# A routing table summed by matmuls, a gate applied at eviction, and token sums that start from the residual

**Trace summary.** How to read it: one execution, slowest core, us unless ns; L and a number is a source line. 1 busy time by engine, 2 the same in 40 slices (tenths; PEclk the granted TensorE clock), 3 DMA queues, 4 the chain that set the end, 5 groups by cost and what they waited for, 6 DMA issues and landing times.

```text
span 1746.9 us, 21512 instructions
## 1 busy us (share of the span) xinstructions
PE 1531.0 (88%) x6357; PEld 888.0 (51%) x6358; DVE 642.2 (37%) x990; ACT 491.8 (28%) x633; POOL 329.7 (19%) x298
## 2 busy tenths in 40 slices
PE   5999899897999899999999898569878999889981
PEld 2555566553445688874788785223323333333330
DVE  1121255752212466653677554501111222212224
ACT  3433113113211212201331022033333444344431
POOL 0000044610001243330001200512211222222220
PEclk7999999898999999999999998889989999999995
DMA  8210102003121100002656604288999899998823
GB/s 322 77 49 24 48 0 97 0 1 123 54 73 55 54 12 13 7 1 84 241 201 235 248 37 169 82 358 304 378 377 385 312 360 333 397 393 261 323 36 148
DMA packets 47980, 291.37 MB, mean 167 GB/s; under 512 B 11311, under 2 KB 14327, under 8 KB 25272
## 3 DMA queue, kind: packets, MB, share of 16 engines
q1 hardware_dynamic: 31384, 259.03, 37.7%
q0 software_dynamic: 13648, 27.44, 6.6%
q10 hardware_dynamic: 2896, 4.20, 0.8%
HBM read 280.06 MB, written 29.97 MB: 177 GB/s over the span
## 4 chain that ended last, share of the span: by engine, by line
PE 39%; DMA 9%; DVE 5%; issue 3%; SPq 2%; ACT 1%; POOL 1%; ACTq 0%; DVEq 0%; POOLq 0%
PE ps L1179 12%; PE ps L1022 8%; PE ps L1197 6%; DMA arena<-in_w_down 5%; PE ps L1677 3%; DMA arena<-in_w_gu 2%; PE ps L1025 2%; PE ps L1170 1%; SPq L1329 1%; PE ps L1691 1%; PE ps L903 1%; PE ps L1711 1%; DMA arena<-in_w_in 1%; PE ps L987 1%; PE ps L1189 1%
## 5 line engine op out<-in xcount | busy, mean ns | idle before, releaser
L1179 PE MATMUL ps<-arena 128*64 x656 | 301.2, 614 | 28.2 <-ACT arena L1219 25.3
L1182 PE MATMUL ps<-arena 128*64 128x512 f32 x656 | 301.2, 614 | 0.0
L578 PE MATMUL ps<-arena 128*128 128x512 f32 (+1 forms) x736 | 296.3, 559 | 1.9 <-ACTq L541 1.9
L1211 ACT COPY arena<-arena 128x2048 f32 x82 | 155.0, 1899 | 341.5 <-PE ps L1182 194.4
L578 PEld LDWEIGHTS ps<-arena 128*128 128x128 f32 x736 | 140.5, 194 | 142.0 <-issue 136.3
L1179 PEld LDWEIGHTS ps<-arena 128*64 128x64 f32 x656 | 91.9, 142 | 223.7 <-issue 221.8
L1197 PE MATMUL ps<-arena 128*64 x328 | 152.3, 608 | 29.6 <-issue 29.6
L1199 PE MATMUL ps<-arena 128*64 128x512 f32 x328 | 152.5, 609 | 0.0
L1506 POOL DMA_INDIRECT token_outputs<-arena x41 | 68.1, 1660 | 389.5 <-DVE arena L2220 220.3
L903 PE MATMUL ps<-arena 128*128 128x256 f32 x512 | 120.1, 395 | 9.7 <-DVE arena L940 9.7
L903 PEld LDWEIGHTS ps<-arena 128*128 128x128 f32 x512 | 101.0, 199 | 28.3 <-DVE arena L940 9.3
(11 more groups left out here) (318 smaller groups left out, 2309.5 us busy)
## 6 DMA issues: line engine op xcount, KB each, us to landing
arena<-in_w_gu SPq DMA_DIRECT2D x53, 2048.0 KB, 12.0
arena<-in_w_down SPq DMA_DIRECT2D x53, 1024.0 KB, 12.5
arena<-in_w_in SPq DMA_DIRECT2D x30, 1024.0 KB, 4.8
arena<-in_ada SPq DMA_DIRECT2D x24, 1024.0 KB, 4.8
arena<-in_w_hy_out SPq DMA_DIRECT2D x4, 1024.0 KB, 4.8
arena<-in_w_ssm_out SPq DMA_DIRECT2D x4, 1024.0 KB, 4.9
arena<-in_w_o SPq DMA_DIRECT2D x4, 1024.0 KB, 6.0
arena<-token_outputs SPq DMA_DIRECT2D x8, 512.0 KB, 7.4
```

What stands on the lines that cost most here:

```text
L578: mm = nc.tensor.matmul(bank(g % 4)[:, 0:n], ring[:, item % RING, k, c * P:(c + 1) * P], hT[:, k, t0:t0 + n], start=(k == 0), stop=(k == K ...
L1179: nc.tensor.matmul(bank(u)[0:HB, :], xgT[:, u, k, 0:HB], arena[:, bass.ds(off + (ring_at + k * 2 * DE), 2 * DE)], start=(k == 0), stop=(k ...
L1182: mm = nc.tensor.matmul(bank(u)[HB:P, :], xgT[:, u, k, HB:P], gu_b[:, k, :], start=(k == 0), stop=(k == KD - 1))
L1211: return nc.scalar.copy(gu_b.rearrange("p k n -> p (k n)")[:, half * n:(half + 1) * n], arena[:, bass.ds(off + (ring_at + half * n), n)])
```

**Old kernel.**

| what | value |
|---|---|
| median of 3 runs | 1741.15 us (1740.21 to 1750.91) |
| profiled execution: its time / its span | 1748.74 us / 1746.9 us |
| PE, DVE, ACT, POOL busy | 1531.0, 642.2, 491.8, 329.7 us |
| DMA busy share, 1195 to 1240 us / 1240 to 1300 us | 1.00 / 0.97 |
| DMA busy share, 1300 to 1400 / 1400 to 1500 / 1500 to 1600 us | 0.93 / 0.96 / 0.94 |
| weight loads of experts | 53 of 2048 KB and 53 of 1024 KB |

**Task.**

```python
xf = h.reshape(512, 1024)                     # h = modulated rmsnorm of x1
scores = sigmoid(xf @ router_w)               # 64 experts
idx = top 6 of (scores + bias) within the best 4 of 8 groups
w = take(scores, idx); w = w / sum(w) * 2.5
for each block of rows of one expert e:
    y = (silu(xf[tok] @ e_gate[e]) * (xf[tok] @ e_up[e])) @ e_down[e]
    acc[tok] += y * wt[:, None]
shared = (silu(xf @ sh_gate) * (xf @ sh_up)) @ sh_down
x = x1 + gate * (acc + shared)
out = rmsnorm(x) * final_g
```

**Modification.** The slot table isn't written to DRAM any more: DVE compares each pair's row and block with a row of numbers, and PE sums the products of these markers with token numbers and weights in one PSUM bank. The ranks are formed after the first shared product instead of the third. The gate is multiplied where PSUM is evicted, both halves on DVE. The token sums in DRAM start from residual plus gated shared output. SyncE loads the third slots' experts in another order and at another signal, and PE reads two table entries at another place of its loop.

```diff
+        def slots_pe(pe, t):
+            pe.wait_ge(s_mark, t + 1)
+            for k in range(TOPK):
+                mm = nc.tensor.matmul(bank(7)[:, 0:2 * NBLK], row_mark[:, t % 2, k, :],
+                                      slot_parts[:, t % 2, k].rearrange("p a n -> p (a n)"),
+                                      start=(t == 0 and k == 0), stop=(t == LT_ - 1 and k == TOPK - 1))
+            mm.then_inc(s_slm, 1)
+        def slots_dve(dve, link, t):
+            u = t % 2
+            if t >= 2:
+                dve.wait_ge(s_slm, t - 1)
+            V.tensor_tensor(row_mark[:, u], each(iota_row, TOPK), over(row_f[:, t], P), ALU.is_equal)
+            link(V.tensor_tensor(pair_mark[:, u], each(iota_row[:, 0:NBLK], TOPK), over(pair_f[:, t], NBLK), ALU.is_equal))
+            V.tensor_scalar(slot_parts[:, u, :, 0, :], pair_mark[:, u], col(cols, "token", t), None, ALU.mult)
+            V.tensor_tensor(slot_parts[:, u, :, 1, :], pair_mark[:, u], over(w_tok[:, t], NBLK),
+                            ALU.mult).then_inc(s_mark, 1)
...
             sp.wait_ge(s_brow, 2)
-            sp.wait_ge(s_dst, LT_)
-            sp.wait_ge(s_shy, 2 * LT_)
+            sp.wait_ge(s_shm, 4)
...
-            for a in range(PRELOADED, SLOTS):
+            for a in (3, 2, 4):
+                if a == 2:
+                    sp.wait_ge(s_shy, 2 * LT_)
...
-            for c in range(LT_ * TOPK):
...
-                nc.gpsimd.indirect_dma_start(
-                    out=slot_dram, out_offset=bass.IndirectOffsetOnAxis(ap=dest_i[:, c:c + 1], axis=0),
-                    in_=pairs[:, c], in_offset=None).then_inc(s_scat, 16)
...
-                if f == 2:
+                if f == 0:
                     ranks_pe(pe)
+                if f >= 2:
+                    slots_pe(pe, 2 * f - 4)
+                    slots_pe(pe, 2 * f - 3)
...
                     with pe.If(q < pairs_n):
+                        down_off = slot_of(q)
+                        down_ready = nc.tensor.value_load(table[0:1, bass.ds(q * 2, 1)], min_val=1, max_val=E)
...
-                        off = slot_of(q)
                         pe.wait_ge(s_hte, q + 1)
-                        ready = nc.tensor.value_load(table[0:1, bass.ds(q * 2, 1)], min_val=1, max_val=E)
-                        pe.wait_ge(s_dready, ready)
+                        pe.wait_ge(s_dready, down_ready)
...
             act.wait_ge(s_ready, ready)
-            act.wait_ge(s_yst, 16 * LT_)
+            act.wait_ge(s_h2st, 16 * LT_)
             for half in range(2):
                 copy_gu(off, half).then_inc(s_bgu, 1)
+            for t in range(LT_):
+                act.wait_ge(s_y0, 2 * t + 2)
+                act.dma_start(y_dram[t * P:(t + 1) * P, :], y_start[:, t]).then_inc(s_yst, 16)
...
-                        act.wait_ge(s_ym, q * 2 + 1)
-                        act.wait_ge(s_sca[u], i * 16)
-                        nc.scalar.copy(yo[:, u, 0:512], bank(5)).then_inc(s_yea, 1)
...
+            dve.wait_ge(s_slm, LT_)
+            V.tensor_scalar(tokens, bank(7)[:, 0:NBLK], float(PAD_TOKEN), None, ALU.add)
+            V.tensor_scalar(sum_rows, bank(7)[:, 0:NBLK], half_row, float(PAD_TOKEN), ALU.add, ALU.add)
+            V.tensor_copy(slot_w, bank(7)[:, NBLK:2 * NBLK]).then_inc(s_tok, 1)
...
-                    V.tensor_copy(y_sh[:, t, cs], bank(6 + half)).then_inc(s_shx, 1)
...
+                    V.tensor_tensor(y_add[:, n % 2], bank(6 + half), gate_row[:, cs], ALU.mult).then_inc(s_shx, 1)
+                    dve.wait_ge(s_shx, n + 1)
+                    V.tensor_tensor(y_start[:, t, cs], y_start[:, t, cs], y_add[:, n % 2], ALU.add).then_inc(s_y0, 1)
...
+                        dve.wait_ge(s_ym, q * 2 + 1)
+                        dve.wait_ge(s_sca[u], i * 16)
+                        V.tensor_tensor(yo[:, u, 0:512], bank(5), gate_row[:, 0:512], ALU.mult).then_inc(s_yea, 1)
                         dve.wait_ge(s_ym, q * 2 + 2)
-                        dve.wait_ge(s_sca[u], i * 16)
-                        V.tensor_copy(yo[:, u, 512:1024], bank(6)).then_inc(s_yeb, 1)
+                        V.tensor_tensor(yo[:, u, 512:1024], bank(6), gate_row[:, 512:1024], ALU.mult).then_inc(s_yeb, 1)
...
-                    link(V.tensor_tensor(y_all[:, t], y_all[:, t], y_odd[:, t], ALU.add))
-                    link(V.tensor_tensor(y_all[:, t], y_all[:, t], rows[:, 3], ALU.mult))
-                    V.tensor_tensor(x1[:, t], x1[:, t], y_all[:, t], ALU.add).then_inc(s_cx, 1)
+                    V.tensor_tensor(x1[:, t], y_all[:, t], y_odd[:, t], ALU.add).then_inc(s_cx, 1)
```

More of the change, by code:

```diff
@@ L37 @@
 SCALE_R = 2.5
-PAIR_STRIDE = 8
-PAD_PAIR = 2 * L * PAIR_STRIDE
+PAD_TOKEN = 2 * L
 HB = P // 2
@@ L56 @@
                ("ssm_w", 36), ("ssm_b", 12), ("hy_w", 72), ("hy_b", 24), ("neg_t", 4), ("not_t0", 4),
-               ("mlp", 6), ("jcol", 1)):
+               ("mlp", 6), ("jcol", 1), ("token", 4)):
     COLS[_n] = (_at, _at + _w)
@@ L148, in build @@
         ones = fixed.take(P)
-        cols = fixed.take(N_COLS + N_COLS % 2)
+        cols = fixed.take(-(-N_COLS // 8) * 8)
         fold4 = fixed.take(32)
@@ L244, in build @@
         bias_row = r.take(E)
-        iota_row = r.take(E)
-        pairs = r.take(LT_ * TOPK, 2, dtype=I32)
+        iota_row = r.take(P)
         sg = r.take(2, DE)
[L248 to L251, removed]
+        slot_w = r.take(NBLK)
         tokens = r.take(NBLK, dtype=I32)
         sum_rows = r.take(NBLK, dtype=I32)
-        half_row = r.take(1, dtype=I32)
+        half_row = r.take(1)
         idx_g = r.take(2, 1, dtype=I32)
@@ L296, in build @@
         arank = r.take(E)
-        slot_k = r.take(LT_, TOPK)
+        row_f = r.take(LT_, TOPK)
+        pair_mark = r.take(2, TOPK, NBLK)
         pair_i = r.take(LT_, TOPK, dtype=I32)
@@ L312, in build @@
         xg = r.take(2, D)
+        row_mark = Region(r.at).take(2, TOPK, P)
         xgT = r.take(2, KD, P)
-        y_sh = h2
+        y_start = x1
         yo = rows[:, 0:2]
+        slot_parts = Region(rows_at).take(2, TOPK, 2, NBLK)
         gu_b = Region(h2_at).take(KD, 2 * DE)
@@ L345, in build @@
         n2_row = squares2
+        gate_row = rows[:, 3]
+        y_add = Region(h2_at + LT_ * D + D).take(2, 512)
         fin_row = rows[:, 2]
@@ L358, in build @@
         IN_ROWS = IN_FILTER + 32
-        IN_ROUTER = IN_ROWS + 64
+        IN_ROUTER = IN_ROWS + 48
         IN_FINAL = IN_ROUTER + 16
@@ L452, in build @@
         s_h2st = sem("h2_stored")
-        s_wt = sem("pair_weights_ready")
         s_yst = sem("token_sums_started")
@@ L464, in build @@
         s_brow = sem("block_row_ready")
[L465 to L468, removed]
+        s_mark = sem("slot_markers_ready")
+        s_slm = sem("slot_table_summed")
         s_tok = sem("token_table_ready")
@@ L487, in build @@
         s_yeb = sem("output_high_copied")
+        s_y0 = sem("residual_and_shared_added")
         s_cx = sem("final_residual_ready")
@@ L507, in build @@
         y_dram = nc.dram_tensor("token_outputs", (2 * L, D), F32, kind="Internal").ap()
-        slot_dram = nc.dram_tensor("slot_table", (P * NBLK, 2), I32, kind="Internal").ap()
         def merge_item(n):
@@ L1224, in hidden @@
         def hidden(u, at, first=False):
-            return V.scalar_tensor_tensor(hh[:, u, :], bank(u)[:, DE:2 * DE], slot_w[:, 0, 1:2] if first else
-                                          slot_w[:, bass.ds(at, 1), 1], sg[:, u, :], ALU.mult, ALU.mult)
+            return V.scalar_tensor_tensor(hh[:, u, :], bank(u)[:, DE:2 * DE], slot_w[:, 0:1] if first else
+                                          slot_w[:, bass.ds(at, 1)], sg[:, u, :], ALU.mult, ALU.mult)
         def final_act(act, t):
@@ L1298, in _ @@
                     sp.dma_start(bias_row, d["router_bias"].partition_broadcast(P)).then_inc(s_in, 16)
-                    sp.dma_start(iota_row, d["iota64"]).then_inc(s_in, 16)
-                    sp.dma_start(pairs, d["pairs"]).then_inc(s_in, 16)
+                    sp.dma_start(iota_row, d["iota"]).then_inc(s_in, 16)
             def load_gu(slot, e):
@@ L1334, in _ @@
             sp.wait_ge(s_brow, 2)
-            sp.wait_ge(s_dst, LT_)
-            sp.wait_ge(s_shy, 2 * LT_)
+            sp.wait_ge(s_shm, 4)
             sp.sem_inc(s_pseen, 1)
             active_n = nc.sync.value_load(nstep[0:1, 1:2], min_val=TOPK, max_val=E)
-            for a in range(PRELOADED, SLOTS):
+            for a in (3, 2, 4):
+                if a == 2:
+                    sp.wait_ge(s_shy, 2 * LT_)
+                    sp.sem_inc(s_pseen, 1)
                 e = expert_at(a)
@@ L1444, in _ @@
             nc.gpsimd.memset(xg, 0.0).then_inc(s_xz, 1)
-            nc.gpsimd.memset(pad_tab[:, :, 0:1], PAD_PAIR).then_inc(s_xz, 1)
-            nc.gpsimd.memset(pad_tab[:, :, 1:2], 0).then_inc(s_xz, 1)
-            pool.wait_ge(s_xz, 3)
+            pool.wait_ge(s_xz, 1)
             for t in range(LT_):
```

(50 more changed lines are left out.)

**Effect.** Faster: a run takes 1.2% less time than it did.

Five runs of the changed kernel have a median of 1724.15 us (1723.11 to 1727.44). Five of the kernel before have 1745.5 us (1740.21 to 1750.91); the three of them that the prediction started from lay lower, at 1741.15 us. The ratio is 0.9884, with a 95% interval of 0.9861 to 0.9908: some 20 us faster, clear of the noise but less than 2%. Two later series of the kernel before, thirteen runs each, have 1744.6 and 1747.21 us. The ratios to before of two experiments, the order undone and the loads behind the gate matmuls, go by the second of these series, those of the other four by the first.

A forecast was written before the change was run, and what follows sets the result against it. It took waits between DVE and PE before the loop, PE's register loads and late weights in it, and DVE's chain at the end as limits; 18 + 9 + 8 = 35 us gave 1706 us, range 1688 to 1724.

The forecast's parts named there:

- The earlier start: Between shared expert and expert loop: early ranks and matmul-built table bring weight DMA 18 us, PE 24 us earlier; 18 counted.
- The loop: Expert loop: register loads moved ahead of the gate matmuls stay hidden, removing idle time before down matmuls; 9 us gained.
- strongest way to be slower: Loop: four register loads before gate matmuls open 1.5 us in each of 41 pairs, 62 us, giving 1777 us; slower 0.02.
- Weights as a limit: Expert loop: DMA engines 0.93 to 1.00 busy from 1195 to 1600 us, so much of PE's gain becomes waiting for weights.
- Both evictions on DVE, off the path: Expert loop: taking both evictions on DVE adds about 0.7 us per 12.4 us pair, off the path.
- The end: Kernel's end: four tiles each lose a multiply and an add on DVE, 9.8 us, of which 8 remain.

**Why the prediction was right about the ends and wrong about the loop.**

The measured gain, some 20 us, comes mainly from the order of the ranks. With the ranks formed after the first shared product, and nothing else changed, the kernel took 1730.85 us against 1744.6 us, 13.75 us less. With that order undone in the changed kernel it took 1736.23 us, 12.1 us more than the changed kernel's 1724.15 us. Before, DVE had idled 14.29 us for the ranks and PE then 11.52 us for DVE. The rest is one add instead of three DVE operations per tile at the end, 8.0 us by the trace, and the summed table with the earlier requests for weights, 4.6 us by the traces on top of the order, which no run tells apart; against it stand 3.4 us lost in the expert loop.

**The earlier start, forecast at 18 us: right in mechanism, and in size partly by luck.** From the first shared product to the first expert matmul the changed kernel takes 65.0 us instead of 83.8 us, 18.8 us less. But the 18 us stood for the requests for weights; for PE itself 24 us were forecast. The marks on the way were near: DVE resumed at 1074.9 us (forecast 1077), the tokens stood at 1101.4 us (1106), the first weights were asked for at 1107.9 us (1112). The other two experts' weights, which wait for the shared outputs, were asked for only from 1118.3 us, 12.1 us before the first request of the kernel before. PE started at 1127.5 us, not 1125, since SyncE signals the experts that are loaded ahead only behind its other requests, and PE waited 7.38 us. That wait cost next to nothing: with the signal given at once PE started 3.5 us earlier and the kernel took 1723.37 us, as the next steps waited for weights by so much more. The table is the change's name, but with the order of the ranks undone the summed table and the rest gave only 6.5 of the 18.8 us: PE's idle time moved from the shared outputs to the markers' matmuls (10.55 us). With the order changed and the table left in DRAM that stretch took 69.6 us, 14.2 us less than before.

**The loop, forecast 9 us shorter: wrong, it is 3.4 us longer.** Each step of the loop reads two table entries into registers for its down matmuls; the change reads them at the head of the step, and the prediction counted on their being hidden there. This is the step that failed, and with it the loop's term of 9 us: "The loads move ahead of the gate matmuls, where two such loads show no gap." Two loads fit there unseen, four do not. The idle time of 0.68 to 0.71 us ahead of the down matmuls turned into 0.7 and 1.1 us in turn ahead of the gate matmuls, and an undisturbed step grew from 12.46 us to 12.83 us on average. With the two loads put back the changed kernel took 1719.94 us and its loop 560.3 us, as before; with only the loads moved the kernel before took 1751.35 us and its loop 564.1 us, 3.6 us more. The prediction had this as its strongest way to be slower, at 1.5 us in each step, with the same cause, but the gap of 0.7 us ahead of the down matmuls went at the same time, and the net cost was 0.37 us in an undisturbed step. Nor did every step pay it: counted by the timelines against the kernel with the loads put back, 30 steps took 9.2 us longer together, the ten around the waits for weights took 2.6 us less, and the last step, which has no gate matmuls, 2.9 us less.

With the two loads at a third place they were hidden. Behind the gate matmuls, where PE still has over 6 us of matmuls to run, both gaps go, an undisturbed step takes 11.69 us and the kernel 1703.39 us, 20.8 us less than the changed kernel. The Trainium skill's "Perfetto Trace Analysis", under "Sequencer Loop", says that a sequencer pushes engine instructions into a queue and starts executing control instructions in its own code (ucode). If table loads are such control instructions, the three places agree with it. The same two loads go with a gap of 0.7 us ahead of the down matmuls, where one of them stands behind a wait for DVE; of 0.7 or 1.1 us with two more beside them behind a 3.4 us pass of down matmuls; and with none behind a long run of matmuls. That the place decides is shown; that it is the length of the run there was not tested by itself.

**Weights as a limit: right in kind, too large in size.** The prediction let weights take most of the 27.1 us of gaps in the loop and left 9 us. With the loads hidden behind the gate matmuls all these gaps went. PE's waits behind the copies of weights grew from 23.1 us in the kernel before to 29.0 us, and 5.8 us of waits for gathered rows came new, so some of it is taken. But the loop was still 17.3 us shorter than before (543.2 against 560.5 us), nearly twice the 9 us.

**Both evictions on DVE, off the path: right.** With them, and the loads of the down matmuls at their old place, the loop took 560.3 us against 560.5 us.

**The end, forecast at 8 us: right.** From the last eviction to the end it took 29.6 us instead of 37.6 us. DVE lost 9.8 us of work, and the second tile's add now waits 1.96 us for its load.

**The sum.** 18.8 - 3.4 + 8.0 is 23.4 us by the profiles, against 35 forecast; the loop's term alone was 12.4 us too high. Between the medians of the runs the gain is 21.35 us. The base adds to the miss: the three runs of before that were known had a median of 1741.15 us, all five 1745.5 us, so the forecast of 1706 us also started 4.35 us too low. The measured 1724.15 us lies just above the upper end of the forecast range, 1724 us.

**What to carry to other kernels.**

When two engines wait for each other within one stage, look at what the later one waits for and move its producer to the earliest place in the other's program: here one line was worth 13.75 us, more than the new way of building the table with the earlier requests for weights (4.6 to 6.5 us by the traces). A register load isn't off the path because it was moved; look at what its engine still has to run there. Behind gate matmuls of over 6 us two loads were free, while behind a 3.4 us pass two were free and four were not. An earlier start of an engine counts only as far as its data also comes earlier, so ask for the data first.

**What the runs showed of the hardware.**

Table loads into PE's registers show up as idle time of PE, put down to "issue", that depends on their place and number: 0.68 to 0.71 us for two ahead of the down matmuls, none for two ahead of the gate matmuls, 0.7 or 1.1 us for four there, the two values in turn from step to step, and none for two behind the gate matmuls. With 1.1 us the next step's start came 13.0 us after the last, with 0.7 us 12.6 us. With the gaps gone the same DMA engines delivered more: from 1330 to 1500 us they moved 359 GB/s at a busy share of 0.97, against 337 GB/s at 0.91 in the changed kernel, so a busy share above 0.9 was no proof that weights set the pace. Behind 11.52 us of idle time eight matmuls took 6.01 us at a mean granted clock of 0.61, and behind 1.30 us the same eight took 3.70 us at 1.00.
